# A decoder layer on eight cores: w_ada loaded in pairs of chunks, and the first two blocks normed between the pairs

### What is the reference?

```python
mod = (jax.nn.silu(c) @ w_ada + b_ada).reshape(c.shape[0], N_MOD, 1, D_MODEL)
sh1, sc1, g1, shm, scm, gm, sh2, sc2, g2 = [mod[:, i] for i in range(N_MOD)]
h = modulate(rms_norm(x, ln_ffn1_pre), sh1, sc1)          # h * (1 + sc1) + sh1
x = x + 0.5 * g1 * rms_norm(swiglu(h, ffn1_w_gate, ffn1_w_up, ffn1_w_down), ln_ffn1_post)
# mixer: w_in, an RG-LRU and an HGRN2 group, w_out; then the second FFN in the same form
```

### What does the change do?

w_ada's first 16 pieces are loaded as 8 pairs, scale chunk c and shift chunk c together. TensorE computes a pair into one of two banks; VectorE makes the coefficients A and shift of that chunk as soon as the pair is there, and then a chunk of `x * A * rstd`. The sums of squares of block 0 stand behind pair 1, those of block 1 behind pair 3. ScalarE squares both blocks first and then adds the shifts. The chunks of block 1 come behind chunks 5, 6 and 7 of block 0. TensorE runs six matmuls whose result nobody reads ahead of pairs 5, 6 and 7 and behind pair 7. The first gate matmuls of block 0 wait chunk by chunk. SyncE loads xs behind block 0 of x, and blocks 2 and 3 of x when all 16 chunks of h are there. Three small constants are loaded behind the second j of the FFN's weights.

```diff
     for b in range(4):
         cols = slice(b * 512, (b + 1) * 512)
+        if b == 2:
+            sp.wait_ge(k.act_h, 16)
         sp.dma_start(out=k.x[:, :, cols], in_=k.xT_d[:, :, cols]).then_inc(k.ld_x[b], 16)
+        if b == 0:
+            sp.dma_start(out=k.xs[:], in_=k.xsT_d).then_inc(k.ld_xs, 16)
...
+WARM = 6
+
+LAST = {5: (0, 1, 2), 6: (3, 4, 5), 7: (6, 7)}
+
+
+def head_chunks(c):
+
+    return [(0, c)] + [(1, d) for d in LAST.get(c, ())]
...
+def tensor_head(k):
+
+    pe = k.nc.tensor
+    pe.wait_ge(k.dve_const, 7)
+    pe.wait_ge(k.act_silu_c, 1)
+    for c in range(8):
+        if c >= 5:
+            tensor_warm(k)
+        bank = k.pb[5 + c % 2]
+        if c >= 2:
+            pe.wait_ge(k.dve_head, 2 * c - 1)
+        for which, g in ((0, 8 + c), (1, c)):
+            w = tensor_ring(k, ("ada", g))
+            for d in range(8):
+                mm = pe.matmul(bank[:, 17 * which:17 * which + 17], w[:, d, :], k.siluT[:, d, :], start=(d == 0),
+                               stop=(d == 7))
+            mm.then_inc(k.pe_ada, 1)
+        if c == 1:
+            tensor_s1(k, 0, k.pb[4][:, 0:NS])
+            tensor_prenorm(k, k.pb[0], None)
+        if c == 3:
+            tensor_prenorm(k, k.pb[1], None)
+    tensor_warm(k)
+
+
+def tensor_warm(k):
+
+    for i in range(WARM):
+        k.nc.tensor.matmul(k.pb[7][:], k.ones_d[:], k.resets[:], start=True, stop=True)
+
+
+def scalar_head_norm(k):
+
+    act = k.nc.scalar
+    act.wait_ge(k.ld_xs, 16)
+    scalar_s1_square(k, 0)
+    for b in range(2):
+        act.wait_ge(k.ld_x[b], 16)
+        for c in range(8):
+            summed = scalar_square(k, k.x[:, c, b * 512:(b + 1) * 512])
+        scalar_rstd(k, k.pb[b], summed)
+        if b == 0:
+            scalar_s1_rs(k, 0, k.pb[4][:, 0:NS])
+    for c in range(8):
+        act.wait_ge(k.dve_head, 2 * c + 3)
+        for b, d in head_chunks(c):
+            scalar_shift(k, 0, k.hT[b], d, k.n_act.tmp)
+            k.n_act.tmp += 1
+
+
+def vector_head_norm(k):
+
+    dve = k.nc.vector
+    one_b = k.mt[:, 0, 0:8]
+    dve.tensor_scalar(one_b, k.cst[:, C_BADA + 8:C_BADA + 16], 1.0, None, ALU.add).then_inc(k.dve_head, 1)
+    dve.wait_ge(k.dve_head, 1)
+    for c in range(8):
+        dve.wait_ge(k.pe_ada, 2 * c + 2)
+        bank = k.pb[5 + c % 2]
+        dve.scalar_tensor_tensor(k.A[0][:, c, :], bank[:, 0:17], one_b[:, c:c + 1],
+                                 k.cst[:, C_LN + c:C_LN + c + 1].broadcast_to([128, 17]), ALU.add,
+                                 ALU.mult).then_inc(k.dve_head, 1)
+        dve.tensor_scalar(k.shT[:, c, :], bank[:, 17:34], k.cst[:, C_BADA + c:C_BADA + c + 1], None,
+                          ALU.add).then_inc(k.dve_head, 1)
+        dve.wait_ge(k.dve_head, 2 * c + 2)
+        for b, d in head_chunks(c):
+            i = k.n_dve.tmp
+            k.n_dve.tmp += 1
+            k.n_dve.h += 1
+            if d == 0:
+                dve.wait_ge(k.act_rstd, b + 1)
+            if i >= 2:
+                dve.wait_ge(k.act_h, i - 1)
+            dve.scalar_tensor_tensor(k.tmp[i % 2][:], k.x[:, d, b * 512:(b + 1) * 512], k.A[0][:, d, 0:1],
+                                     k.rstd[b][:], ALU.mult, ALU.mult).then_inc(k.dve_tmp, 1)
+            k.n_dve.tmp_free[i % 2] = (k.act_h, i + 1)
...
     if fi == 0:
-        k.nc.gpsimd.dma_start(out=k.kcm[:], in_=k.kc_d).then_inc(k.ld_kc, 16)
-        k.nc.gpsimd.dma_start(out=k.wabd[:], in_=k.wabd_d).then_inc(k.ld_wabd, 16)
-        k.nc.gpsimd.dma_start(out=k.wxbd[:], in_=k.wxbd_d).then_inc(k.ld_wxbd, 16)
-        for g in list(range(8, 16)) + list(range(8)):
-            gpsimd_ada(k, g)
+        for c in range(8):
+            gpsimd_ada(k, 8 + c)
+            gpsimd_ada(k, c)
...
                 for c in range(8):
+                    if n == 0:
+                        pe.wait_ge(k.act_h, head_place(0, c))
                     mm = pe.matmul(pg[:], wg[:, c, :], k.hT[bi][:, c, :], start=(c == 0), stop=(c == 7))
```

More of the change, by code:

```diff
@@ L167, in _build @@
     k.pe_ada, k.dve_mod, k.dve_coef = sem("pe_ada"), sem("dve_mod"), sem("dve_coef")
+    k.dve_head = sem("dve_head")
     k.act_sq, k.pe_sq, k.act_ln, k.act_rstd = sem("act_sq"), sem("pe_sq"), sem("act_ln"), sem("act_rstd")
@@ L304, in sync_all @@
     sp.dma_start(out=k.cst[:], in_=k.cst_d).then_inc(k.ld_cst, 16)
-    sp.dma_start(out=k.xs[:], in_=k.xsT_d).then_inc(k.ld_xs, 16)
     for b in range(4):
         cols = slice(b * 512, (b + 1) * 512)
+        if b == 2:
+            sp.wait_ge(k.act_h, 16)
         sp.dma_start(out=k.x[:, :, cols], in_=k.xT_d[:, :, cols]).then_inc(k.ld_x[b], 16)
+        if b == 0:
+            sp.dma_start(out=k.xs[:], in_=k.xsT_d).then_inc(k.ld_xs, 16)
     sp.wait_ge(m["hst_"], NU)
@@ L354, in sync_S_load @@
     sp.dma_start(out=k.Ss[i % NSS], in_=k.S0_d[bs, hd].rearrange("b k v -> k b v")).then_inc(k.ld_S[i % NSS], 16)
-def tensor_head(k):
-    k.nc.tensor.wait_ge(k.dve_const, 7)
 def scalar_head(k):
@@ L419, in tensor_ada @@
     w = tensor_ring(k, ("ada", g))
-    if g == lo and batch == 0:
-        pe.wait_ge(k.act_silu_c, 1)
     if g == lo and batch in (2, 3):
-        pe.wait_ge(k.dve_mod, batch - 1)
+        pe.wait_ge(k.dve_head, 17)
     o = (g - lo) * 17
@@ L427, in tensor_ada, with head_place @@
     mm.then_inc(k.pe_ada, 1)
+WARM = 6
+LAST = {5: (0, 1, 2), 6: (3, 4, 5), 7: (6, 7)}
+def head_chunks(c):
+    return [(0, c)] + [(1, d) for d in LAST.get(c, ())]
+def head_place(b, c):
+    return [x for d in range(8) for x in head_chunks(d)].index((b, c)) + 1
+def tensor_head(k):
[20 more added lines that the diff above has]
+    tensor_warm(k)
@@ L514, in scalar_shift @@
                    bias=k.shT[:, 8 * l + c, 0:1]).then_inc(k.act_h, 1)
[L517 to L528, removed]
 def vector_tmp(k, in0, col, free):
@@ L550, in vector_scaled @@
     vector_tmp(k, k.x[:, c, blk * 512:(blk + 1) * 512], k.A[l][:, c, 0:1], (k.act_h, k.n_dve.h))
-def vector_prenorm(k, l, blk):
-    for c in range(8):
-        vector_scaled(k, l, blk, c)
 def vector_residual(k, blk, c, y, G):
@@ L601, in gpsimd_ffn @@
                 gpsimd_ada(k, g)
+            if p == 0 and j == 1:
+                k.nc.gpsimd.dma_start(out=k.kcm[:], in_=k.kc_d).then_inc(k.ld_kc, 16)
+                k.nc.gpsimd.dma_start(out=k.wabd[:], in_=k.wabd_d).then_inc(k.ld_wabd, 16)
+                k.nc.gpsimd.dma_start(out=k.wxbd[:], in_=k.wxbd_d).then_inc(k.ld_wxbd, 16)
         for dc in range(8):
@@ L611, in tensor_ffn @@
     pe = k.nc.tensor
[L612 to L620, removed]
     for half in range(2):
@@ L674, in tensor_ffn @@
                     if p < 2:
-                        pe.wait_ge(k.dve_mod, 5 if p == 0 else 9)
+                        pe.wait_ge(k.dve_mod, 3 if p == 0 else 7)
                     else:
@@ L706, in tensor_h_ready @@
     if p != 2:
-        pe.wait_ge(k.act_h, (8, 24, 0, 56)[p] + 8 * bi)
+        if p or bi:
+            pe.wait_ge(k.act_h, (8, 24, 0, 56)[p] + 8 * bi)
         return
@@ L794, in scalar_ffn @@
     if fi == 0:
[L795 to L799, removed]
+        scalar_head_norm(k)
     for half in range(2):
@@ L926, in vector_ffn @@
     if fi == 0:
-        vector_ada(k, 0)
-        vector_ada(k, 1)
-        dve.wait_ge(k.dve_coef, 1)
+        vector_head_norm(k)
+        dve.wait_ge(k.dve_head, 17)
         vector_s1(k, 0)
-        for bi in range(2):
-            vector_prenorm(k, 0, bi)
     for half in range(2):
@@ L954, in vector_ffn @@
                         dve.wait_ge(k.act_y, 16 * (2 * fi + 1))
-                        dve.wait_ge(k.dve_coef, 2 if fi == 0 else 6)
+                        dve.wait_ge(k.dve_coef, 1 if fi == 0 else 5)
                     vector_residual(k, 2 * half - 2 + i // 8, i % 8, k.yv[i // 8][:, i % 8, :], k.G[l])
@@ L959, in vector_ffn @@
                 if p == 1 and j == 15 and bi == 0:
-                    dve.wait_ge(k.dve_coef, 3)
+                    dve.wait_ge(k.dve_coef, 2)
                     vector_s1(k, 1)
```

### What did one profiled run look like?

How to read it: one execution, slowest core, us unless ns; L and a number is a source line. 1 busy time by engine, 2 the same in 40 slices (tenths; PEclk the granted TensorE clock), 3 DMA queues, 4 the chain that set the end, 5 groups by cost and what they waited for, 6 DMA issues and landing times.

```text
span 1543.2 us, 24945 instructions; the slowest of 8 cores (1540.1 to 1543.5 us)
## 1 busy us (share of the span) xinstructions
PE 1337.8 (87%) x8353; PEld 635.2 (41%) x8353; DVE 624.6 (40%) x1148; ACT 637.4 (41%) x1071; POOL 255.5 (17%) x487
## 2 busy tenths in 40 slices
PE   0389999999999996768787887699999999999990
PEld 0145444444444443333343443244444444444440
DVE  1222221035422026786667777666641035322005
ACT  1431112461121455777777787653223371111221
POOL 3012221112221111111121111011111211111100
PEclk9999999999999997888899999899999999999995
DMA  9947875459995354455565666365985756755323
GB/s 198 210 73 104 124 106 77 61 85 139 146 145 78 56 79 69 63 75 77 74 96 78 95 89 91 51 99 87 190 150 74 107 87 122 131 76 71 58 31 111
DMA packets 97803, 151.66 MB, mean 98 GB/s; under 512 B 10128, under 2 KB 32144, under 8 KB 97680
## 3 DMA queue, kind: packets, MB, share of 16 engines
q0 software_dynamic: 69552, 124.09, 56.0%
q1 hardware_dynamic: 28128, 25.98, 5.6%
HBM read 261.05 MB, written 13.05 MB: 178 GB/s over the span
## 4 chain that ended last, share of the span: by engine, by line
PE 75%; DVE 7%; issue 7%; ACT 7%; DMA 3%; ACTq 0%; DVEq 0%; POOL 0%; POOLq 0%
PE pb L636 20%; PE pb L680 20%; PE pb L647 19%; PE pb L1511 6%; DMA ring<-w_ada 3%; PE pb L470 2%; PE pb L1580 2%; DVE tmp L541 1%; DVE regC L2070 1%; DVE regC L2127 1%; PE pb L1643 1%; PE pb L426 1%; ACT L1870 1%; DVE regC L2171 1%; PE pb L730 1%
## 5 line engine op out<-in xcount | busy, mean ns | idle before, releaser
L636 PE MATMUL pb<-regA,ring 128*128 128x512 bf16 x1408 | 335.0, 381 | 0.4 <-ACT regA L1755 0.4
L647 PE MATMUL pb<-regA,ring 128*128 128x512 bf16 x1408 | 333.8, 380 | 0.0
L680 PE MATMUL pb<-regC,ring 128*128 128x512 bf16 x1408 | 314.1, 379 | 1.2 <-DVE modpart L444 1.2
L948 DVE TENSOR_TENSOR regC<-sg,pb 128x512 bf16<-128x512 f32 x176 | 121.0, 688 | 402.8 <-PE pb L647 369.1
L813 ACT ACTIVATE sg<-pb 128x512 f32<-128x512 f32 x176 | 105.0, 597 | 415.4 <-PE pb L636 412.3
L647 PEld LDWEIGHTS pb<-regA,ring 128*128 128x128 bf16 x1408 | 138.2, 98 | 167.3 <-issue 2.1
L680 PEld LDWEIGHTS pb<-regC,ring 128*128 128x128 bf16 x1408 | 137.2, 98 | 164.9 <-issue 1.2
L636 PEld LDWEIGHTS pb<-regA,ring 128*128 128x128 bf16 x1408 | 130.0, 98 | 145.1 <-issue 4.7
L1511 PE MATMUL pb<-regA,ring 128*128 128x512 bf16 x640 | 173.9, 422 | 8.7 <-ACT regC L1836 4.4
L832 ACT ACTIVATE regB<-pb 128x512 f32<-128x512 f32 x64 | 38.2, 596 | 206.0 <-PE pb L680 205.9
L541 DVE SCALAR_TENSOR_TENSOR tmp<-xT_sb,Acoef,rstd 128x512 f32<-128x512 f32 x64 | 45.8, 749 | 187.3 <-ACT rstd L501 147.8
(11 more groups left out here) (248 smaller groups left out, 1331.5 us busy)
## 6 DMA issues: line engine op xcount, KB each, us to landing
ring<-w_in POOLq DMA_DIRECT2D x96, 256.0 KB, 4.6
ring<-w_gate POOLq DMA_DIRECT2D x88, 256.0 KB, 6.0
ring<-w_up POOLq DMA_DIRECT2D x88, 256.0 KB, 5.5
ring<-w_ada POOLq DMA_DIRECT2D x72, 256.0 KB, 6.2
ring<-w_down POOLq DMA_DIRECT2D x64, 256.0 KB, 5.0
ring<-w_out POOLq DMA_DIRECT2D x40, 256.0 KB, 4.6
xT_sb<-xT SPq DMA_DIRECT2D x4, 2048.0 KB, 46.6
yT<-xT_sb SPq DMA_DIRECT2D x4, 2048.0 KB, 9.1
```

The source lines that it names most:

```text
L636: mm = pe.matmul(pg[:], wg[:, c, :], k.hT[bi][:, c, :], start=(c == 0), stop=(c == 7))
L647: mm = pe.matmul(pu[:], wu[:, c, :], k.hT[bi][:, c, :], start=(c == 0), stop=(c == 7))
L680: mm = pe.matmul(py[:], wd[j // 8][:, j % 8, :], k.actT[bi][:, j, :], start=(j == 0), stop=(j == NJ - 1))
L948: dve.tensor_tensor(k.actT[bi][:, j, :], k.sg[n % 2][:], k.pb[2 + n % 2][:], ALU.mult).then_inc(k.dve_act, 1)
```

### How long did it take before?

| | before |
|---|---|
| median of 3 runs | 1547.65 us (1546.48 to 1713.17) |
| profiled execution, span of the slowest core | 1543.2 us |
| PE busy | 1337.8 us, 87% |
| ACT busy, DVE busy | 637.4 us, 624.6 us |
| PE busy in the first five slices of 40 (38.6 us each) | 0, 3, 8, 9, 9 tenths |
| DMA busy in the same slices | 9, 9, 4, 7, 8 tenths |
| `PE MATMUL pb<-siluT,ring` x576 (w_ada) | 22.8 us busy, idle before it 48.9 us, of which 48.0 us for `ring<-w_ada` |
| `PE MATMUL pb<-sq,ones_d` x128 (sums of squares) | 43.0 us busy, idle before it 12.0 us, for ScalarE's `sq` |

### Faster or slower?

The kernel now needs 1.1% less time.

The changed kernel takes 1529.32 us, the median of 4 runs (1527.24 to 1628.93), against 1547.72 us before: 18.4 us less. The ratio of the two is 0.9885, with a 95% interval of 0.9868 to 0.9901, which is 15.3 to 20.4 us. Executions in which one die had a lower granted clock, such as those of 1713.17 and 1628.93 us above and of 1585.08 and 1746.41 us in the second experiment, are left out of every ratio here, while a median may hold them.

What follows compares the result with a forecast made beforehand. The prediction took the head as the bound, with TensorE hardly working until about 81 us. Block 1's gate starting 17.5 us earlier, plus 1.5 to 2 us from the clock, gave 1547.65 - 19 = 1528.5 us, range 1521 to 1537.

Steps and rivals of the forecast that it cites:

- When block 1 of x lands: In the head: block 1 lands near 41 us, since nothing ahead of it in its queue changes but the xs load.
- The sixteen chunks of h: In the head, after rstd near 48 us: sixteen chunks alternating between VectorE and ScalarE take some 14 us, to 62 us.
- Where block 1 starts: End of the head: block 1's gate matmuls start at about 64 instead of 81.4 us, 17.5 us earlier.
- The clock: TensorE's first matmuls of block 1: the dummy matmuls should keep the clock up, saving another 1.5 to 2 us.
- Blocks 2 and 3 of x put off: In the load queues: the delayed blocks share them with FFN weights that ten ring slots hold ahead; no loss counted.
- The sum: Whole kernel: 1547.65 - 19 = 1528.5 us, from the earlier start of block 1's gate and the clock.
- The way to a slower time that the forecast named: In the head: w_ada pieces take block 1's queue share, it lands near 60 us, h ends at 81 us; time 1551 us.

Runs made afterwards that it cites:

- the second experiment: The changed kernel without SyncE's wait, so all of x is loaded at once: 1527.54 and 1530.82 us in the two executions that count, ratio 0.9890.

### Why was the prediction right, and which term of it missed?

The main cause of the measured 18.4 us: before, ScalarE squared both blocks and TensorE summed them only when the last piece of w_ada had been used, and now they do so ahead of it, as soon as each block of x is there. With that one reordering in the kernel before, and no other part of the change, the time fell from 1546.41 to 1530.26 us, 16.2 us. The prediction gave this reason, and its time, 1528.5 us, lies 0.8 us from the measured 1529.32 us (1547.65 - 19 is 1528.65, a slip of 0.15 us). Its terms are less exact than that, and for one of them it gave the wrong reason.

- **When block 1 of x lands.** The step that failed is that nothing in the transfers ahead of block 1 changes but the small load of xs, so that it lands near 41 us. In the changed kernel's profiled core it landed at 46.7 us, and 40.3 us before. The forecast looked at x's own queue only. What changed was the other queue: three small constants that had stood ahead of w_ada went behind it, so w_ada took a larger part of the DMA engines from the start. With those three loads back in their old place block 1 landed at 41.2 us on the profiled core, and the kernel took 1523.65 us. This term was mis-sized by 5 to 6 us (over the eight cores the mean landing was 40.7 us before, 46.0 us in the changed kernel, and 40.8 us with the three loads back).
- **The sixteen chunks of h.** Forecast as 14 us, measured from 53.0 to 67.1 us, 14.1 us. Inside it, chunks whose coefficients VectorE makes in between come 1.07 us apart, the others about 0.83 us.
- **Where block 1 starts.** Forecast 17.5 us earlier. Measured over eight cores, 14.3 us (82.3 to 68.0 us). The late landing cost about 5 us of it. Some 1.4 us came back because the forecast read core 1 alone, where block 1 opened at 80.9 us before, while the mean of the eight cores was 82.3 us. With the three constants back, and so with the landing that the forecast assumed, block 1 opened at 63.3 us, close to the forecast's 63.5: the rest of this path came out near its size.
- **The clock.** Forecast to save 1.5 to 2 us, by dummy matmuls that keep it up. From the opening of block 1 to the first down matmul the time fell by 2.1 us, from 165.8 to 163.7 us in the mean of the eight cores, so the size was right. The reason was not: the kernel before with the squares moved alone, which has no dummy matmuls, takes 163.6 us there, and the changed kernel without them 164.0 us. Before, the first gate and up groups of block 1 took 3.57 and 2.72 us on core 1; with the squares moved alone they take 1.89 us each on every core, and the slow stretch falls on block 0's matmuls just ahead. In the changed kernel's profiled core, with the dummies, the granted clock still fell to 0.72 between 60 and 70 us. What the dummies do add is small: without them the first down matmul starts 0.9 us later, and the kernel took 1531.69 us, 2.4 us more, with intervals that overlap.
- **Blocks 2 and 3 of x put off.** Forecast as no loss, and none is seen. It is no gain either: with all of x loaded at once the ratio to the kernel before is 0.9890, against 0.9885 with the wait.
- **The sum.** The forecast's 19 us stands against 16.4 us in the head by the first down matmul and 17.1 us by the last. The measured gain has an interval of 15.3 to 20.4 us, which holds all three. That the total came so near is in part luck: a late landing that the forecast didn't have took about 5 us off, and with the landing that it did have, the three constants back in place, the kernel came out 22.8 us below the kernel before (1546.41 - 1523.65), some 4 us more than the 19.

The way to a slower time that the forecast named, w_ada taking block 1's share of the queues, did come about, but for 5 to 6 us and not for 20, and so it only ate part of the gain. What the rest of the change is worth can be read where that is undone: with the constants back, the pairs and all the rest stand 6.6 us below the squares moved alone (1530.26 - 1523.65 us). In the kernel as changed they stand 0.9 us below by the medians and 2.8 us by the ratios, within the intervals.

### What carries over to other kernels?

Work that needs only the data, such as a norm's squares and sums, belongs ahead of the wait for its coefficients, in the order of every engine that takes part; here that alone gave 16.2 us. When the last arrival ahead of the first matmuls has changed from a weight to an activation, look again at every load that shares the DMA engines with it, on other queues too: moving three small constants back to their old place gave 4.5 to 5.7 us. Where a change has several parts, run the part that the chain of waits names alone: putting off two loads gave nothing measurable by itself.

### What did the runs show of the hardware?

In these runs three small loads at the head of GpSimd's queue decided how fast SyncE's queue moved in the first microseconds. With the three constants ahead of w_ada again, SyncE's queue on core 7 had 1.28 MB through by 10 us, against 0.88 MB in the changed kernel, and GpSimd's queue 0.16 MB against 0.38 MB. The DMA queues of core 7 in the first 10 us (packets, MB, share of 16 engines), with the constants first:

```profile
q1 hardware_dynamic: 839, 1.28, 60.0%
q0 software_dynamic: 235, 0.16, 13.8%
```

The same rows of the changed kernel:

```profile
q0 software_dynamic: 201, 0.38, 38.6%
q1 hardware_dynamic: 642, 0.88, 37.9%
```

Most of the lead falls between 5 and 8 us. With the constants first GpSimd's queue moved one packet there and SyncE's 340 (0.70 MB, 99.1% of the engines' time); in the changed kernel, where w_ada was already coming in, it was 100 packets and 185 (0.38 MB, 41.6%). Why GpSimd's queue stood nearly still there, with its first loads issued, no run shows.

The granted clock differed between cores of one execution in the same stretch of the same program. Between 60 and 70 us of the changed kernel core 1 kept 1.00, which is the 2.4 GHz level, and block 0's first up group took 1.9 us; the profiled core 2 had 0.72 in the mean, so part of the stretch at 1.2 GHz, and the same group took 3.6 us by the timeline, though both had run the same 24 dummy matmuls just before and waited 3 us for the same chunk of h.
